# Expert layers of a hybrid step: the last two pairs combined on TensorE, the late gate-up load in two parts, and an earlier meeting point

## What was changed

- The last two pairs, not only the last, are combined on TensorE: two matrices (`combs`), accumulated in PSUM by `combine(q, t, n)`; the first of the two pairs is multiplied while TensorE waits for the last loads.
- The scatters of the last two pairs are no longer waited for before the rows are read back; the two reads of a token block share one semaphore.
- The later half of the last gate-up comes in two parts, and TensorE waits for each.
- The weights of the combination are computed behind the first `rows_in` and turned behind `gate_up(0)`; the idle matmul ahead of `gate_up(1)` is gone.
- GpSimd lets the engines go on without waiting for its last scatters; `ys_free` keeps the next use of `ys` behind them.
- VectorE does all four gathers of the first two token blocks before the last row copy, the two of the third behind it, and then the three sums.

```diff
-                        for half, landed in enumerate((None, late_in)):
+                        for lo, hi, landed in ((0, 4, None), (4, 6, late_in), (6, 8, last_in)):
                             for i in pair(LAST):
-                                load_half_gate_up(sp, layer, i, slot(i), half, landed)
+                                load_some_gate_up(sp, layer, i, slot(i), lo, hi, landed)
                         sp.wait_ge(scattered, 1)
+                        sp.wait_ge(d_done, LAST)
...
+                        for q in range(2):
+                            for t in range(NT):
+                                r = ROWS[t]
+                                tr = pe.transpose(ps[:, CB[q], OFF[t]:OFF[t] + r], chosen[0:r, q, t, :], ident[0:r, 0:r])
+                            tr.then_inc(comb_turned, 1)
+
+                    def combine(q, t, n):
+                        return pe.matmul(ps[0:ROWS[t], 2 * t + n, :], combs[q][:, OFF[t]:OFF[t] + ROWS[t]],
+                                         ys[:, q, n * 512:(n + 1) * 512], start=(q == 0), stop=(q == 1))
+
+                    def add_last(t):
+                        for n in range(2):
+                            mm = combine(1, t, n)
+                        mm.then_inc(comb_done, 1)
...
-                            if j == LAST and k == KD // 2:
+                            if j == LAST and k == 4:
+                                pe.wait_ge(y_act, LAST)
+                                pe.wait_ge(y_dve, LAST)
+                                for n in range(2):
+                                    combine(0, 0, n)
                                 pe.wait_ge(late_in, 32)
+                            if j == LAST and k == 6:
+                                pe.wait_ge(last_in, 32)
...
                         idle_work(4, 6)
-                        turn_weights()
                         turn(w, 0)
                         gate_up(0)
+                        turn_weights()
                         turn(w, 1)
                         for j in range(PAIRS):
                             if j + 1 < LAST:
-                                idle_work(1, MAP)
+                                if j:
+                                    idle_work(1, MAP)
                                 gate_up(j + 1)
+                            if j == LAST:
+                                combine(0, 1, 0)
                             turn_hidden(j)
+                            if j == LAST:
+                                combine(0, 1, 1)
...
+                        combine(0, 2, 0)
...
-                        combine()
+                        add_last(0)
+                        add_last(1)
+                        combine(0, 2, 1)
+                        add_last(2)
                         meet(pe, w)
...
                         act.activation(spare[:, 0:1], eps[:, 0:1], ACT.Silu)
-                        act.wait_ge(comb_turned, 1)
-                        act.activation(comb[:, :], ps[:, MAP, 0:TOK], ACT.Copy).then_inc(comb_in, 1)
                         rows_in(0)
+                        for q in range(2):
+                            act.wait_ge(comb_turned, q + 1)
+                            act.activation(combs[q][:, :], ps[:, CB[q], 0:TOK], ACT.Copy)
                         silu(0)
...
-                            if j == LAST:
-                                pool.wait_ge(ys_out[0], PER_WINDOW * w + 16 * (PAIRS // 2))
-                                pool.wait_ge(ys_out[1], PER_WINDOW * w + 16 * (PAIRS // 2 - 1))
+                            if j == LAST - 1:
+                                for p in range(2):
+                                    pool.wait_ge(ys_out[p], PER_WINDOW * w + 16 * (PAIRS // 2 - 1))
                                 pool.sem_inc(scattered, 1)
                                 for got in got_in:
-                                    pool.wait_ge(got, 16)
+                                    pool.wait_ge(got, 32)
                             scatter(j)
                         pool.reg_mov(n_windows, load_windows(pool))
-                        for p in range(2):
-                            pool.wait_ge(ys_out[p], PER_WINDOW * (w + 1))
-                            pool.sem_inc(passed, 1)
                         pool.wait_ge(arrived, 4)
...
                         pool.sem_inc(go, 1)
+                        for p in range(2):
+                            pool.wait_ge(ys_out[p], PER_WINDOW * (w + 1))
+                        pool.sem_inc(ys_free, 1)
...
+                        for q in range(2):
+                            ins = v.tensor_tensor(wk_here[:, q, :, :], pair_of[:, :, :, LAST - 1 + q], wk[:, :, :], ALU.mult)
...
+                        for q in range(2):
+                            for t in range(NT):
+                                ins = v.tensor_scalar(chosen[:, q, t, :], onehot[:, 0, t, :], wk_here[:, q, 0, t:t + 1], None,
+                                                      ALU.mult)
...
+                        for q in range(2):
+                            for t in range(NT):
+                                ins = v.scalar_tensor_tensor(out=chosen[:, q, t, :], in0=onehot[:, 1, t, :],
+                                                             scalar=wk_here[:, q, 1, t:t + 1], in1=chosen[:, q, t, :],
+                                                             op0=ALU.mult, op1=ALU.add)
+                        ins.then_inc(weighed, 1)
...
+                        rows_in(0)
                         weigh(each)
-                        rows_in(0)
                         with v.If(w < 1):
                             residual(once)
                         hidden(0)
...
-                        gathered(each, 0, 0)
-                        gathered(each, 0, 1)
-                        gathered(each, 1, 0)
+                        for t in range(2):
+                            for k in range(2):
+                                gathered(each, t, k)
                         rows_out(w, LAST)
-                        gathered(each, 1, 1)
-                        summed_up(w, 0)
-                        gathered(each, 2, 0)
-                        gathered(each, 2, 1)
+                        for k in range(2):
+                            gathered(each, 2, k)
                         each.settle(v)
                         v.sem_inc(arrived, 1)
-                        summed_up(w, 1)
-                        summed_up(w, 2)
+                        for t in range(NT):
+                            summed_up(w, t)
                         meet(v, w)
```

More of the change, by code:

```diff
@@ L221, in load_gate_up, with load_some_gate_up @@
                          a["experts"][layer * EXPERTS + i][:, 0:2 * KD * FF]).then_inc(gate_up_in[i % RING], 16)
-        def load_half_gate_up(sp, layer, i, slot, half, landed=None):
+        def load_some_gate_up(sp, layer, i, slot, lo, hi, landed=None):
             def part(x):
-                return x.rearrange("p (g k f) -> p g k f", g=2, k=KD)[:, :, half * KD // 2:(half + 1) * KD // 2, :]
+                return x.rearrange("p (g k f) -> p g k f", g=2, k=KD)[:, :, lo:hi, :]
             sp.dma_start(part(slot[:, 0:2 * KD * FF]),
@@ L1137, in expert_layer @@
                 hi1 = buf(st, "hi1", [P, WEXP])
-                aff = wide("aff")
+                head = buf(st, "head", [P, TOK])
+                picks = head[:, 0:2 * NT * EXPERTS].rearrange("p (k t e) -> p k t e", k=2, t=NT)
+                aff = head[:, 2 * NT * EXPERTS:3 * NT * EXPERTS].rearrange("p (t e) -> p t e", t=NT)
                 spent = buf(st, "spent", [P, TOK])
                 sel, took = (spent[:, i * NT * EXPERTS:(i + 1) * NT * EXPERTS].rearrange("p (t e) -> p t e", t=NT) for i in range(2))
-                picks = buf(st, "picks", [P, 2, NT, EXPERTS])
                 top = spent[:, 2 * NT * EXPERTS:3 * NT * EXPERTS].rearrange("p (t g e) -> p t g e", t=NT, g=MGROUPS)
-                comb = spent
+                combs = [head, spent]
                 gs, geq = wide("gs", MGROUPS), wide("geq", MGROUPS)
@@ L1157, in expert_layer @@
                 ys = buf(st, "ys", [P, 2, D])
-                wk_here, wk_far = buf(st, "wk_here", [P, 2, NT]), buf(st, "wk_far", [P, 2, NT])
+                wk_here, wk_far = buf(st, "wk_here", [P, 2, 2, NT]), buf(st, "wk_far", [P, 2, NT])
+                chosen = ys[:, :, :].rearrange("p b d -> p (b d)")[:, 0:2 * NT * P].rearrange("p (q t s) -> p q t s", q=2, t=NT)
                 onehot = work[:, 0:2 * NT * P].rearrange("p (k t s) -> p k t s", k=2, t=NT)
@@ L1177, in expert_layer @@
                 (ids_made, map_done, index_set, turned, xs_act, xs_dve, gu_done, silu_done, h_done, ht_done,
-                 ht_copied, d_done, y_act, y_dve, win_dve, arrived, half_done, weighed, comb_turned, comb_in, late_in, scattered,
+                 ht_copied, d_done, y_act, y_dve, win_dve, arrived, half_done, weighed, comb_turned, late_in, last_in, scattered,
                  *got_in) = in_window = [s(n) for n in [
```

(35 more changed lines are left out.)

## What the kernel has to compute

```python
def hier_moe(x, router, router_bias, w_gate, w_up, w_down):
    ...
    aff = jax.nn.sigmoid((xt @ router).astype(jnp.float32))
    sel = (aff + router_bias.astype(jnp.float32)).reshape(n, MOE_GROUPS, EXPERTS_PER_GROUP)
    group_score = jnp.sum(lax.top_k(sel, GROUP_TOPK_SCORE)[0], axis=-1)
    grp = jnp.argmax(group_score, axis=-1)
    ...
    _, loc = lax.top_k(sel_in, EXPERT_TOPK)
    eidx = grp[:, None] * EXPERTS_PER_GROUP + loc
    wts = jnp.take_along_axis(aff, eidx, axis=1)
    wts = wts / jnp.sum(wts, axis=-1, keepdims=True)
    gate = jnp.einsum('nk,nke->ne', wts, jax.nn.one_hot(eidx, N_EXPERTS, dtype=jnp.float32))
    for g in range(MOE_GROUPS):
        sl = slice(g * EXPERTS_PER_GROUP, (g + 1) * EXPERTS_PER_GROUP)
        hg = jax.nn.silu(jnp.einsum('nd,edf->nef', xt, w_gate[sl])) * jnp.einsum('nd,edf->nef', xt, w_up[sl])
        hg = hg * gate[:, sl, None].astype(hg.dtype)
        out = out + jnp.einsum('nef,efd->nd', hg, w_down[sl], preferred_element_type=jnp.float32)
    return out.astype(x.dtype).reshape(bsz, t, d)
...
xp = layer_norm(DEEPNORM_ALPHA * xp + fp, ln_ffn_g[i], ln_ffn_b[i])
```

## Where the time went without the edit

| | before |
|---|---|
| median of the runs | 1174.97 us |
| profiled execution, own time | 1176.87 us |
| its span | 1174.2 us |
| granted TensorE clock, mean | 0.963 |
| TensorE matmul busy | 1071.9 us (91%) |
| VectorE busy | 453.2 us (39%) |
| ScalarE busy | 235.7 us (20%) |
| GpSimd busy | 131.2 us (11%) |
| DMA, mean | 266 GB/s |
| chain that ended last: wait for `ring<-in_experts` | 8% of the span |
| chain that ended last: gate-up matmuls, L1402 | 6% of the span |

### Its profile

One profiled execution on the slowest core, in us unless ns is written; L12 is line 12 of the kernel. 1 busy time (PEld: TensorE's weight loads), 2 busy tenths in 40 slices (PEclk: granted clock), 3 DMA queues, 4 the chain that ended last, 5 costly groups with the idle time before them and its releaser, 6 DMA issues. The chain is left out here.

```text
span 1174.2 us, 13976 instructions
## 1 busy us (share of the span) xinstructions
PE 1071.9 (91%) x4918; PEld 543.4 (46%) x4918; DVE 453.2 (39%) x1169; ACT 235.7 (20%) x556; POOL 131.2 (11%) x197
## 2 busy tenths in 40 slices
PE   7899999998999989999897789899899899998973
PEld 6677767664334533333332446455654433333321
DVE  0788645537655551221113722322104612211117
ACT  0211223115002221121111312321213112111112
POOL 0000104200000011111111041220000111110110
PEclk9899999999999999999989789999999999999997
DMA  7129411205464999999998664454257599999993
GB/s 286 75 90 375 191 73 72 108 7 215 186 235 165 404 360 423 421 424 424 424 420 304 272 188 152 156 168 170 117 222 301 184 411 422 423 421 423 422 373 120
DMA packets 54913, 312.01 MB, mean 266 GB/s; under 512 B 13058, under 2 KB 13954, under 8 KB 34242
## 3 DMA queue, kind: packets, MB, share of 16 engines
q1 hardware_dynamic: 43426, 298.04, 63.5%
q0 software_dynamic: 11264, 12.61, 3.2%
q10 hardware_dynamic: 160, 0.52, 0.1%
HBM read 300.61 MB, written 33.59 MB: 285 GB/s over the span
## 5 line engine op out<-in xcount | busy, mean ns | idle before, releaser
L1402 PE MATMUL ps<-ring,xsT 128*64 128x512 f32 x704 | 163.8, 619 | 23.6 <-DMA ring<-in_experts 19.2
L1757 DVE TENSOR_TENSOR work<-work,ps 128x256 f32<-128x256 f32 x32 | 13.5, 421 | 269.1 <-ACT work L1486 269.1
L434 PE MATMUL ps<-XT,ring 128*128 128x320 f32 x384 | 108.1, 446 | 9.6 <-DMA ring<-in_w_in 5.1
L1402 PEld LDWEIGHTS ps<-ring,xsT 128*64 128x64 f32 x704 | 55.2, 142 | 129.3 <-issue 121.5
L434 PEld LDWEIGHTS ps<-XT,ring 128*128 128x128 f32 x384 | 75.3, 197 | 41.6 <-issue 7.5
L1429 PE MATMUL ps<-ring,hT 128*64 128x512 f32 x352 | 80.4, 599 | 1.5 <-ACT hT L1490 0.9
L1402 PE MATMUL ps<-hi,xsT 128*64 128x512 f32 x320 | 74.1, 617 | 6.3 <-DMA hi<-in_experts 6.3
L366 PE MATMUL ps<-XT,ring 128*128 128x320 f32 x256 | 76.9, 445 | 0.0
L1551 POOL DMA_INDIRECT y_dram<-ys,index x32 | 32.4, 1013 | 375.8 <-DVE ys L1789 342.7
L1327 PE MATMUL ps<-C 128*128 128x512 f32 x140 | 71.6, 631 | 0.6 <-PEq L836 0.3
L1543 POOL DMA_INDIRECT XT<-x_dram,index x32 | 32.9, 1027 | 315.0 <-DVE index L1686 283.7
(11 more groups left out here) (347 smaller groups left out, 1396.0 us busy)
## 6 DMA issues: line engine op xcount, KB each, us to landing
ring<-in_experts SPq DMA_DIRECT2D x36, 2048.0 KB, 24.6
ring<-in_experts SPq DMA_DIRECT2D x60, 1024.0 KB, 21.2
hi<-in_experts SPq DMA_DIRECT2D x20, 2048.0 KB, 24.9
hi<-in_experts SPq DMA_DIRECT2D x20, 1024.0 KB, 27.7
ring<-in_w_in SPq DMA_DIRECT2D x9, 2048.0 KB, 11.7
ring<-in_latent SPq DMA_DIRECT2D x60, 256.0 KB, 4.2
ring<-in_w_out SPq DMA_DIRECT2D x4, 2048.0 KB, 7.4
ring<-in_state SPq DMA_DIRECT2D x4, 1024.0 KB, 7.9
```

Source lines behind the costliest of these rows:

```text
L434: return pe.matmul(ps[:, q, 0:TOK], ring[:, u, k * 512 + q * P:k * 512 + (q + 1) * P], XT[:, k, :], start=(k == 0), stop=(k == KD - 1))
L1402: mm = pe.matmul(ps[e * SLOTS:(e + 1) * SLOTS, GU[p], :].rearrange("p (g f) -> p g f", g=2), xsT[:, p, k, e * SLOTS:(e + 1) * SLOTS], w[:, ...
```

## Expected

The prediction took the kernel to be bound by the stream of expert weights and what follows it: 3.6 us won minus 1.7 lost, 1.9 in each of two layers, 3.8 us off, giving 1171.2 us, range 1164 to 1179.

## Measured

The kernel now needs 0.59% more time.

| | before | after |
|---|---|---|
| median of 20 runs | 1179.11 us (1173.78 to 1188.48) | 1186.22 us (1180.14 to 1193.03) |
| ratio | | 1.0059, 95% interval 1.0037 to 1.0080 |
| profiled execution, own time | 1176.87 us | 1188.69 us |
| its span | 1174.2 us | 1187.0 us |
| granted TensorE clock, mean | 0.963 | 0.958 |

The kernel became slower, by about 7 us. The spans of the two profiled executions lie 12.8 us apart, which is more. The first thing to read is therefore where each layer of experts begins and ends in them. The index computation on VectorE (the instruction that writes `index` as int32) opens the part that the change touches. In layer one it started at 409.07 us before and at 417.49 us after, behind code that the change leaves alone. So the whole spans must not be subtracted.

What follows compares the result with a forecast made beforehand.

Steps and rivals of the forecast that it cites:

- 3.6 us per layer: End of each expert layer: the closing norm's first reciprocal comes near 1158.6 us instead of 1162.17, 3.6 us earlier per layer.
- A quarter of the last gate-up left after the last load, 1.8 us less: Last gate-up: after the last load 8 matmuls remain in place of 16, half of 3.68 us, saving 1.8 us.
- Row copies 1.2 us earlier, counting 0.6 us for four gathers in front: End of layer: row copies come some 1.2 us earlier, as four gathers ahead of them eat part of the 1.8.
- No third gather, no wait for the combining matmuls, and no wait of ScalarE for GpSimd: After the last row copy: one gather (1.27 us) fewer, no wait for combining matmuls, ScalarE's 5.24 us wait gone.
- the start gives back about 1.7 us per layer: Start of each expert layer: second row inputs and second gate-up come about 2.6 us later, load stream ends about 1.7 later.
- the rival that the forecast named: Ahead of the second gate-up: TensorE idles over 3 us, clock drops, slots free another 4 us later per layer; about 1179 us.

## Afterwards

### Why the prediction was wrong

Forecast were 1171.2 us and a range up to 1179; the median became 1186.22 us, against 1179.11 us before. The forecast took 3.8 us off a first median of 1174.97 us; measured were 7.1 us on top.

**Main cause.** The matmuls that combine the last pair but one were put where TensorE had no time to spare. Two of them, 1.98 us together, stand between the two halves of the last gate-up; another, 1.07 us, stands ahead of the very last matmuls. With these three moved ahead of the last gate-up, into a stretch in which TensorE idled 2.31 us in layer one and 4.04 us in layer two, the kernel took 1179.38 us, ratio 1.0006 (0.9982 to 1.0030) to the kernel before: 6.8 us less than with the change. Not all of it is their place. In layer two the filled stretch also kept the clock up: the first half of the gate-up ran at a granted clock of 1.00 in place of 0.62, and such a half took 3.65 us at 1.00 and 5.35 us at 0.62. In layer one, where the clock was 1.00 in both kernels, the way from the last gate-up to the first reciprocal of the norm still became 2.1 us shorter, so the place counts by itself. How the 3.5 us of layer two divide between place and clock was not measured.

**The step that failed: "3.6 us per layer" off the closing work.** From the start of the last gate-up to the first reciprocal of the norm it got longer, by 1.1 us in layer one and 1.5 us in layer two. The forecast took the closing work to start from the last load, after waits of tens of microseconds on TensorE. But the 23.42 us in the chain are the load's own time. TensorE's longest wait for a load in the experts of layer two was the 4.02 us ahead of the last gate-up. From the kernel before, layer two (start us, us, engine, line, what, idle before; PEld is TensorE's weight load):

```profile
1137.48 9.07 PE L1402 MATMUL ps<-ring,xsT 128*64 128x512 f32 x32 [4.02 <-DMA ring<-in_experts]
...
1142.89 0.20 PEld L1402 LDWEIGHTS ps<-ring,xsT 128*64 128x64 f32 x4 [0.95 <-DMA ring<-in_experts]
```

The terms:

- *A quarter of the last gate-up left after the last load, 1.8 us less.* Before the change, the later half's load landed almost as soon as the first half was done, as the first half ran at a granted clock of 0.55 in its first 3.5 us, in both layers. The weight loads between the halves stood still 0.46 us in layer one and 0.95 us in layer two, so no more than that was to be won with this first half, not 1.8 us. The change then put 1.98 us of other matmuls there: from the start of the gate-up to the SiLU behind it it took 9.20 and 10.90 us, where it had taken 8.82 and 9.12. With the later half loaded in one part it took the same 9.20 and 10.90 us. With the matmuls moved it took 7.98 us in both layers, at a granted clock of 1.00.
- *Row copies 1.2 us earlier, counting 0.6 us for four gathers in front.* From the last SiLU to the row copy on VectorE took 5.5 us before and 6.7 and 6.4 us after: besides the gathers, a combining matmul (1.02 us) now stands between the turned hidden product and the down product, which started 0.3 us later for it.
- *No third gather, no wait for the combining matmuls, and no wait of ScalarE for GpSimd.* ScalarE's wait of 5.24 us did vanish, but VectorE was busy with its sums until 1161.86 us, so that wait had hidden behind work and was worth 0.3 us at most in layer two. The stretch from the row copy to the reciprocal shrank by 0.45 and 1.24 us, not by 2.4, for new waits took the place of the old: in layer two the third sum stood 0.94 us for matmuls of the combination, and in layer one VectorE's reciprocal stood 1.45 us (0.39 us before) for ScalarE, whose squares come there behind a result that TensorE computes after the combination.

**The step whose size held, in part by luck: the start gives back about 1.7 us per layer.** From VectorE's index computation, which opens the expert layer, to the last gate-up it took 1.0 us longer in layer one and 2.5 us in layer two. The cause was in part as foreseen: with weighing and residual in front of the second row inputs, the second gate-up began 1.7 and 1.6 us later against that computation, where 2.6 us were forecast. The other part is the rival that the forecast named and left out of its sum, a lower clock behind an idle stretch: TensorE idled 2.64 us and the second gate-up of layer two ran its first five microseconds at a granted clock of 0.50 (1.2 GHz), 10.00 us in place of 7.09. The Trainium skill, in "TensorE: Matmul & The Clock Gate", Part 1, says that "the default state is throttled, and activity releases the throttle"; the trace agrees, 1.00 in the gate-up ahead of the idle stretch, 0.50 behind it and 0.91 in the five microseconds after. So the second gate-up ended 3.4 and 4.5 us later, 1.7 and 2.9 us of it by the lower clock, and the last one began only 1.0 and 2.5 us later: by then the rest had been made up. It didn't become the 4 us of stream per layer that the rival priced. With the residual moved behind the second row inputs that gate-up ran in 7.09 us, the last one began 0.3 and 1.9 us earlier, and the ratio was 1.0054 (1.0024 to 1.0085), against 1.0059 with the whole change: the start alone doesn't explain the loss.

**The net.** Counted in the two profiles, the start cost 3.5 us and the end 2.6 us, 6.0 us with rounding, where the forecast had 3.4 lost and 7.2 won. With those three matmuls moved, the expert layers took 503.1 us against 503.5 before: even with these out of the way the end wins about as much (3.1 us) as the start gives back (2.7 us). The chain that ended last in that kernel no longer came from the expert loads. It ran through the rows read back from `y_dram`, which took 10.69 us and landed at 1158.94 us, as VectorE came to its third gather (1158.96); an end shortened further would meet that wait.

**Open.** The profiled executions of kernels with the change reached the experts 2.6 to 11.5 us later than the two of the kernel before, in untouched code. In five of the six the greater part goes with a lower granted clock in the mixer (0.70 to 0.88 from 240 to 260 us, where it was 1.00 before). But 1.9 to 2.9 us of it were there by 221 us in all six, in part by an idle stretch of TensorE at 128 us (1.94 to 2.28 us, and 1.04 us before). Two to three of the 7.1 us could therefore come from outside the expert layers. The medians neither show nor exclude that, and what lengthens that idle stretch is not known.

### What to carry to other kernels

Work that is to fill a wait must be shorter than what is left of the wait where it stands in the instruction stream. Here the wait between two halves was only as long as the load landed behind the end of the first half, 0.46 and 0.95 us; the idle stretch ahead of the first half, 4.04 us in layer two, took the same work for nothing, and with it filled the granted clock stayed at 1.00. A wait that the profile shows on one engine is worth only the part by which it outlasts the work on the engine that closes the chain, so look at that engine's last busy end before you count it. And where an order is put back to test it, count what the rest of the change has made longer in it.

### What the runs showed of the hardware

Behind the same idle stretch of 2.64 us ahead of the second gate-up, its eight steps took 8.78 us in layer one and 10.00 us in layer two of one execution, where the kernel before, idle for 0.65 us, took 7.09 us in both: the time that the lower clock costs isn't the same twice. Nor does the length of the idle stretch alone tell whether the clock falls: ahead of the last gate-up of layer one TensorE idled 2.31 us in the changed kernel, and the granted clock behind it was 1.00; with the residual moved it idled 2.03 us, and the granted clock behind it was 0.52.
